# Another order for five short stretches of a one-layer decoder step, with the high-part products first in the merge

## The chip, the cores and the metric

The kernel runs on the 8 cores of one Trainium2 chip, each with its own share of the rows. Cores 0 to 3 are one die, 4 to 7 the other. The metric is the device time of one execution in microseconds, set by the slowest core. Engines: PE (TensorE matmul), PEld (its weight loads), DVE (VectorE), ACT (ScalarE), POOL (GpSimd), SP (SyncE, which here only issues DMAs).

## What is computed

One layer of a hybrid decoder in float32 for 512 prompt rows and 8 sample rows, width 1024:

```
h = h + 0.5 * rms_post1( SwiGLU_1( rms_pre1(h) ) )             # FFN 1, hidden width 2816
u = rms_m(h);  q,k,v of mixers A and B, gates gA gB = u @ w_in
oA = dilated sliding-window attention,  oB = stick-breaking attention
m = sigmoid(gA) * (oA @ p_a) + sigmoid(gB) * (oB @ p_b)
h = h + rms_post_m( m @ w_o )                                  # the merge
h = h + 0.5 * rms_post2( SwiGLU_2( rms_pre2(h) ) )             # FFN 2
```

rms(x) is x / sqrt(mean(x^2) + 1e-6) times a gain. The outputs are the rows of h and the new key and value rows of the caches.

## The kernel before

**Tiling.** A core computes FFN 1 and the keys and values for all 512 columns it needs (features on the partitions, tokens along the free dimension); from the gates on it works for its own 66 rows alone (64 prompt rows and 2 sample rows, `M`). There the rows are the stationary operand and the weights stream by in products of 512 columns.

**Three products for one.** Each float32 operand is split into a high part (`fp32r`, made by a copy) and a low part (what is left), and a product is the sum hi*hi, hi*lo, lo*hi (`product`, lines 1456, 1457, 1458). The splitting is work for the other engines: for each weight chunk of 1 MB (128 partitions x 2048 columns) ACT makes the high part (`hi`, line 628; from the chunk `qb0` on `tops`, line 630, in two halves, line 638), and POOL (line 571) the low part, which for two chunks and from `qb0` on is DVE's (`low`, line 976, in two halves, line 983).

**The stream.** All weights come in 96 chunks in a fixed order (`STREAM`): `u0, u1, ...` and `d0, ...` for FFN 1, then keys, values, queries, the gates `g0..g7`, `pa`, `pb0`, `pb1` and `wo0..wo3` for the merge, and `G`, `V`, `D` chunks for FFN 2 up to `G10, V10, D8, D9, D10`. SP issues one DMA for each (line 493) as soon as the raw buffer it goes to is free, that is when the chunk that was there has been split. High and low parts have three buffers each, so the split of a chunk waits until PE has used the chunk three places ahead of it (`wait_through`, line 444).

**Orders written by hand.** Each engine's program is a list in the order of the code, and semaphores tie the lists together. What the change touches is:

- FFN 1, DVE: `up_part` (line 1036) takes an up tile (1040), multiplies by the gate (1045), makes the high part of the hidden tile (1048) and its low part (1050). After the second up tile of a block, `add_down` (line 1056, rows at line 1063) adds the eight output tiles of the down product of the block before, `d{b}_0` to `d{b}_7`, to `f`. Their PSUM banks are 4 to 7, each used twice a block, so PE's fifth tile waits until DVE has read the first. The loop is at line 1067.
- Gates, PE: `gate_part(0, 0)`, the turned queries, `scores_a(0)`, `scores_a(1)` (dilated scores, line 1835), `gate_part(0, 1)`. The scores wait for DVE's copy of the turned queries (line 1176).
- Merge: PE multiplies by `pb0`, `pb1` (`last_pair`, 1815; `rows_part`, 1794), turns the merged rows by a product with the identity (`turn_m`, 1929; transposes have line 1648), and multiplies by `wo0` to `wo3`. ACT makes the high part of the turned rows (`top_of_m`, 899), DVE the low part (`low_m`, 1333). DVE's list there is `add_b(0)`, `low("wo0")`, `low_m(0)`, `low("wo1")`, `add_b(1)`, `low("wo2")`, `low_m(1)`, the halving of a gain row (1347), `low("wo3")`, `low("G0")`.
- Norms after the merge (site 0) and at the end (site 1): ACT squares the two halves of the rows with a running sum (914), DVE adds the two sums (1360), ACT takes the root (919), DVE multiplies by the gain (`under_gain`, 1355), inverts (1364) and adds to the rows (1368).
- Around the start of FFN 2, PE issues 9 products of ones (`keep_clock`, 1499), turns the new rows as DVE makes them, and waits for `low_u2` (1377, row at 1380) ahead of the first product with `G0`.
- The tail: ACT makes the high part of the last hidden tile (`turned_hidden`, row at 951) ahead of the one of `D10`; DVE the hidden tile (1403), `D9`, the low part of the hidden tile (1411), `D10`.

## Time and profile before

| | us |
|---|---|
| median of 3 runs | 652.76 (650.18 to 653.13) |
| the profiled execution, its own time | 652.81 |
| its span on the slowest core (core 3) | 651.0 |
| spans of cores 0 to 7 | 647.8, 646.8, 647.2, 651.0, 645.6, 650.6, 648.4, 645.9 |
| PE, DVE, ACT, POOL busy on core 3 | 634.2, 402.6, 284.0, 177.9 |

All trace times below are microseconds from the start of core 3's span, unless another core is named. The profiled execution took 1.8 us more than the span of its slowest core. A matmul's shown duration includes its way through the array: the next one starts sooner, so the pace is read from start to start.

### The profile page before, as it was taken

What the parts mean: (1) busy time and instruction counts of PE and PEld (TensorE: products, weight loads), DVE (VectorE), ACT (ScalarE), POOL (GpSimd) and SP (SyncE); (2) the same over time, 40 slices, a digit from 0 to 9 for tenths busy, and PEclk for the clock granted to TensorE, in tenths of its full rate; (3) what the DMA queues carried; (4) which work ended last, traced back from release to release, by engine and by line L of the source; (5) the groups of instructions that cost most, each with busy time, mean ns of one, the idle gap of its engine ahead of it and who ended that gap; (6) DMA issues with size and microseconds to landing.
All of it is one profiled execution on the core that took longest, in us unless ns stands there. A gap on an engine that the chain in (4) does not pass through costs nothing.

```text
span 651.0 us, 8696 instructions; the slowest of 8 cores (645.6 to 651.0 us)
## 1 busy us (share of the span) xinstructions
PE 634.2 (97%) x3566; PEld 510.6 (78%) x3566; DVE 402.6 (62%) x533; ACT 284.0 (44%) x344; POOL 177.9 (27%) x88
## 2 busy tenths in 40 slices
PE   8989999999999999999999999999999998999995
PEld 7778888887878788787889999999996654656573
DVE  5684242426262636353554499866769788899885
ACT  5732121131221212121211663584486667877783
POOL 0172535256353544444452410010410000000000
PEclk9989999999999999999999999999999999999999
DMA  7723232494413132222321132362499999999970
GB/s 200 209 73 122 73 121 71 144 317 180 130 65 129 66 113 82 100 94 86 109 72 62 68 124 95 113 212 73 147 310 268 325 342 333 344 346 343 331 277 17
DMA packets 20803, 108.83 MB, mean 167 GB/s; under 512 B 3584, under 2 KB 6658, under 8 KB 8666
## 3 DMA queue, kind: packets, MB, share of 16 engines
q1 hardware_dynamic: 19836, 105.50, 48.7%
q0 software_dynamic: 640, 2.10, 1.2%
q10 hardware_dynamic: 288, 0.68, 0.4%
q8 instruction: 28, 0.46, 0.3%
q14 instruction: 11, 0.09, 0.0%
HBM read 107.32 MB, written 0.95 MB: 166 GB/s over the span
## 4 chain that ended last, share of the span: by engine, by line
PE 84%; DVE 9%; DMA 3%; SPq 1%; ACT 1%; issue 1%; DVEq 1%
PE bank L1456 27%; PE bank L1458 26%; PE bank L1457 26%; DVE hid_lo L1050 3%; DMA raw<-w_stream 3%; DVE w_lo L983 2%; SPq L501 1%; DVE x_up L1045 1%; DVE x_up L1040 1%; PE bank L1697 1%; PE bank L1582 1%; DVE f L1063 1%; DVE rinv L1026 1%; SPq L504 0%; DVEq L974 0%
## 5 line engine op out<-in xcount | busy, mean ns | idle before, releaser
L571 POOL TENSOR_TENSOR w_lo<-raw,w_hi 128x1024 fp32r<-128x1024 f32 x64 | 158.8, 2504 | 202.1 <-ACT w_hi L628 202.1
L1456 PE MATMUL bank<-u_hi,w_hi 128*128 128x512 f32 (+2 forms) x464 | 167.9, 362 | 3.0 <-DVE sg L1033 2.4
L1457 PE MATMUL bank<-u_lo,w_hi 128*128 128x512 f32 (+2 forms) x464 | 166.7, 359 | 0.0
L1458 PE MATMUL bank<-u_hi,w_lo 128*128 128x512 f32 (+2 forms) x464 | 166.6, 359 | 0.0
L628 ACT ACTIVATE w_hi<-raw 128x2048 fp32r<-128x2048 f32 x34 | 65.3, 1921 | 191.9 <-PE bank L1458 121.1
L983 DVE TENSOR_TENSOR w_lo<-raw,w_hi 128x1024 fp32r<-128x1024 f32 x88 | 103.3, 1218 | 16.0 <-ACT w_hi L638 15.8
L638 ACT ACTIVATE w_hi<-raw 128x1024 fp32r<-128x1024 f32 x88 | 88.2, 1055 | 35.3 <-PE bank L1458 35.1
L1456 PEld LDWEIGHTS bank<-u_hi,w_hi 128*128 128x128 f32 x464 | 87.9, 189 | 17.1 <-issue 3.4
L1457 PEld LDWEIGHTS bank<-u_lo,w_hi 128*128 128x128 f32 x464 | 88.1, 190 | 12.8
L1458 PEld LDWEIGHTS bank<-u_hi,w_lo 128*128 128x128 f32 x464 | 88.0, 190 | 12.7
L1456 PE MATMUL bank<-hid_hi,w_hi 128*128 128x512 f32 (+1 forms) x192 | 72.1, 376 | 1.4 <-DVE f L1063 1.4
L1040 DVE TENSOR_TENSOR x_up<-bank,rinv 128x512 f32<-128x512 f32 (+1 forms) x24 | 15.5, 646 | 90.3 <-PE bank L1458 90.3
L1458 PE MATMUL bank<-hid_hi,w_lo 128*128 128x512 f32 (+1 forms) x192 | 71.3, 372 | 0.0
L1457 PE MATMUL bank<-hid_lo,w_hi 128*128 128x512 f32 (+1 forms) x192 | 71.3, 372 | 0.0
L1456 PE MATMUL bank<-w_hi,u_hi 128*128 128x256 f32 (+2 forms) x200 | 66.6, 333 | 0.9 <-DVE u_lo L1380 0.9
L1458 PE MATMUL bank<-w_hi,u_lo 128*128 128x256 f32 (+2 forms) x200 | 66.1, 330 | 0.0
L1457 PE MATMUL bank<-w_lo,u_hi 128*128 128x256 f32 (+2 forms) x200 | 65.9, 330 | 0.0
L1063 DVE TENSOR_TENSOR f<-f,bank 128x512 f32<-128x512 f32 (+1 forms) x80 | 50.3, 657 | 24.6 <-PE bank L1458 24.3
L1033 DVE TENSOR_TENSOR sg<-bank,rinv 128x512 f32<-128x512 f32 (+1 forms) x24 | 15.5, 646 | 57.6 <-PE bank L1458 57.5
L1050 DVE TENSOR_TENSOR hid_lo<-x_up,hid_hi 128x512 fp32r<-128x512 f32 (+1 forms) x24 | 44.3, 1845 | 1.8
L685 ACT ACTIVATE sg<-sg 128x512 f32<-128x512 f32 (+1 forms) x24 | 14.2, 592 | 68.3 <-DVE sg L1033 68.3
L1456 PEld LDWEIGHTS bank<-hid_hi,w_hi 128*128 128x128 f32 x192 | 36.2, 188 | 10.0 <-DVE f L1063 3.9
(255 smaller groups left out, 829.8 us busy)
## 6 DMA issues: line engine op xcount, KB each, us to landing
raw<-w_stream SPq DMA_DIRECT2D x78, 1024.0 KB, 10.5
raw_lane<-w_stream SPq DMA_DIRECT2D x5, 1024.0 KB, 17.9
raw_value<-w_stream SPq DMA_DIRECT2D x4, 1024.0 KB, 20.7
raw_late<-w_stream SPq DMA_DIRECT2D x3, 1024.0 KB, 19.4
raw_last<-w_stream SPq DMA_DIRECT2D x3, 1024.0 KB, 21.3
h<-x_t SPq DMA_DIRECT2D x3, 512.0 KB, 9.4
raw<-w_stream SPq DMA_DIRECT2D x6, 256.0 KB, 10.7
raw_once<-w_stream SPq DMA_DIRECT2D x1, 1024.0 KB, 10.4
```

Source lines behind the costliest of these rows:

```text
L571: done = pool.tensor_tensor(w_lo[:, i % HL, cols], w_raw(STREAM[i])[:, cols], w_hi[:, i % HL, cols].bitcast(F32), ALU.subtract)
L628: act.activation(w_hi[:, i % HL, :], w_raw(STREAM[i]), ACT.Copy).then_inc(hi_made, 1)
L638: act.activation(w_hi[:, i % HL, cols], w_raw(c)[:, cols], ACT.Copy).then_inc(hi_made, 1)
L685: act.activation(x, x, ACT.Silu).then_inc(sg_made, 1)
L983: dve.tensor_tensor(w_lo[:, i % HL, cols], w_raw(c)[:, cols], w_hi[:, i % HL, cols].bitcast(F32), ALU.subtract).then_inc(low_made, 1)
L1033: dve.tensor_tensor(x, bank_of(result)[:, 0:x.shape[1]], rinv[:, columns(g)], ALU.mult).then_inc(read_of(result), 1)
L1040: dve.tensor_tensor(x, bank_of(result)[:, 0:x.shape[1]], rinv[:, columns(g)], ALU.mult).then_inc(read_of(result), 1)
L1050: dve.tensor_tensor(hid_lo[where], x, hid_hi[where].bitcast(F32), ALU.subtract).then_inc(hid_made, 1)
L1063: dve.tensor_tensor(f[:, t, at], f[:, t, at], src, ALU.add).then_inc(read_of(result), 1)
L1456: pe.matmul(out, a_hi, x_hi, start=first, stop=False)
L1457: pe.matmul(out, a_hi, x_lo, start=False, stop=False)
L1458: return pe.matmul(out, a_lo, x_hi, start=False, stop=last)
```

## The change

Nothing is added to or taken from the products, the splits of weights or the DMAs; besides the order, one small DVE addition becomes the bias of ACT's root, one DVE halving of a gain row becomes a factor under the root (`SITE`), and 5 products of ones are added.

```
-START_FILL, MERGE_FILL = 24, 9
+START_FILL, MERGE_FILL, TURN_FILLS = 24, 9, (1, 4)
+SITE = (1.0, 4.0)
...
+        def wait_top(eng, chunk):
+            eng.wait_ge(hi_made, TAIL0 - PIECED + 2 * (AT[chunk] - TAIL0) + 2)
...
             # ACT
-            tops("pb1")
+            tops("pb1", (0,))
             wait_read(act, "so_b")
             act.activation(o_b_hi[:], o_b[:], ACT.Copy).then_inc(o_top, 1)
+            tops("pb1", (1,))
...
             tops("wo2")
+            tops("wo3", (0,))
             top_of_m(1)
-            tops("wo3")
+            tops("wo3", (1,))
...
-            def root_of_sum(count):
-                act.wait_ge(out_sum, count)
-                act.activation(stat[0:M, 25:26], stat[0:M, 24:25], ACT.Sqrt, bias=eps[0:M, 0:1],
-                               scale=1.0 / D).then_inc(root2_made, 1)
+            def root_of_sum(site):
+                act.wait_ge(out_sum, site + 1)
+                act.wait_ge(out_sq, 3 * site + 2)
+                act.activation(stat[0:M, 25:26], stat[0:M, 23:24], ACT.Sqrt, bias=stat[0:M, 24:25],
+                               scale=SITE[site] / D).then_inc(root2_made, 1)
...
+                if b != UPS - 1:
+                    tops(STREAM[i])
                 if STREAM[i] == f"D{BLK - 1}":
                     turned_hidden(UPS - 1)
-                if b != UPS - 1:
-                    tops(STREAM[i])
...
             # DVE
                 dve.tensor_copy(hid_hi[where], x)
+                if meanwhile:
+                    meanwhile()
                 drain()
...
-                gate_up(2 * b + 3)
-                for t in range(KD):
+                gate_up(2 * b + 3, meanwhile=lambda: add_down(f"d{b}_0", 0, slice(None), first=b == 0))
+                for t in range(1, KD):
                     add_down(f"d{b}_{t}", t, slice(None), first=b == 0)
...
+            low("wo0", (0,))
             add_b(0)
-            low("wo0")
+            low("wo0", (1,))
             low_m(0)
             low("wo1")
             add_b(1)
-            low("wo2")
+            low("wo2", (0,))
             low_m(1)
+            low("wo2", (1,))
+            low("wo3")
+            low("G0", (0,))
             dve.wait_ge(gain_rows_ready, 16)
-            dve.tensor_scalar(gain_rows[:, 1, :], gain_rows[:, 1, :], 0.5, None, ALU.mult)
-            for c in ("wo3", "G0"):
-                low(c)
...
             def inverse_of(site, meanwhile):
-                dve.wait_ge(out_sq, 3 * site + 2)
-                dve.tensor_tensor(stat[0:M, 24:25], stat[0:M, 22:23], stat[0:M, 23:24], ALU.add).then_inc(out_sum, 1)
+                dve.wait_ge(out_sq, 3 * site + 1)
+                dve.tensor_scalar(stat[0:M, 24:25], stat[0:M, 22:23], SITE[site] / D, SITE[site] * EPS, ALU.mult,
+                                  ALU.add).then_inc(out_sum, 1)
                 meanwhile()
...
                 low_u2(r)
+            low("G0", (1,))
             low("G1")
...
+                if b == UPS - 1:
+                    low(STREAM[i], (0,))
                 if b == UPS - 1 and ends_block(done, "G"):
                     hidden(b)
...
                 if b == UPS - 1:
-                    low(STREAM[i])
+                    low(STREAM[i], (1,))
...
             # PE: last_pair runs `between` after half of its last part; was ahead of that part
+                        rows_part(results, chunk, 2, x_hi, x_lo, k0 + 2 * e, first and e == 0, e == 1, only=r,
+                                  between=between if (r, e) == (1, 1) else None)
+            def tops_first(result, chunk, kw, cols, x_hi, x_lo, k0, first, last, wait_x, low_early=False):
+                top, low = parts(chunk, kw)
+                out = begin(result) if first else bank_of(result)
+                out = out[0:M, 0:cols.stop - cols.start]
+                wait_top(pe, chunk)
+                for k in range(kw):
+                    pe.matmul(out, x_hi[:, k0 + k, :], top[:, k, cols], start=first and k == 0, stop=False)
+                def with_low(end_here):
+                    wait_split(chunk)
+                    for k in range(kw):
+                        mm = pe.matmul(out, x_hi[:, k0 + k, :], low[:, k, cols], start=False,
+                                       stop=end_here and k == kw - 1)
+                    return mm
+                if low_early:
+                    with_low(False)
+                wait_x()
+                for k in range(kw):
+                    mm = pe.matmul(out, x_lo[:, k0 + k, :], top[:, k, cols], start=False,
+                                   stop=last and low_early and k == kw - 1)
+                if not low_early:
+                    mm = with_low(last)
...
-            scores_a(0)
-            scores_a(1)
-            gate_part(0, 1)
+            def all_scores_a():
+                scores_a(0)
+                scores_a(1)
+            gate_part(0, 1, between=all_scores_a)
...
-            wait_read(pe, "mt_0")
-            rows_part(("wo_0", "wo_1"), "wo0", 2, mt_hi, mt_lo, 0, True, False)
-            rows_part(("wo_0", "wo_1"), "wo1", 2, mt_hi, mt_lo, 2, False, False, only=0)
+            def merge_part(c, r):
+                if r == 0 and c % 2 == 0:
+                    pe.wait_ge(mt_top, c // 2 + 1)
+                mm = tops_first(f"wo_{r}", f"wo{c}", 2, slice(r * N, (r + 1) * N), mt_hi, mt_lo, 2 * c, c == 0, c == 3,
+                                lambda: wait_read(pe, f"mt_{c // 2}"), low_early=c == 0)
...
+            merge_part(0, 0)
+            merge_part(0, 1)
+            merge_part(1, 0)
             turn_m(1)
-            rows_part(("wo_0", "wo_1"), "wo1", 2, mt_hi, mt_lo, 2, False, False, only=1)
-            wait_read(pe, "mt_1")
-            last_pair(("wo_0", "wo_1"), ("wo2", "wo3"), mt_hi, mt_lo, 4)
+            merge_part(1, 1)
+            for c in (2, 3):
+                merge_part(c, 0)
+                merge_part(c, 1)
             keep_clock(bank_of("mt_0"), MERGE_FILL)
             for r in range(2):
                 pe.wait_ge(ho_made, r + 1)
                 turn_rows(f"ot_{r}", h_o[:, r * N:(r + 1) * N], 4)
+                keep_clock(bank_of("mt_0"), TURN_FILLS[r])
+            def first_up_part(chunk, result, e):
+                if result == "Ug0":
+                    pe.wait_ge(u2_top, e + 1)
+                mm = tops_first(result, chunk, 4, slice(0, N), u2_hi, u2_lo, 4 * e, e == 0, e == 1,
+                                lambda: pe.wait_ge(u2_split, e + 1))
...
+                        if b == 0 and (kind, e) != ("V", 1):
+                            first_up_part(f"{kind}{2 * b + e}", result, e)
+                            continue
```

## Rows read from the trace of the kernel before

**Rows 1.** PE's waits over the span: us in total, times, longest us.

```profile
PE bank L1456 <- DVE w_lo L983: 2.2, 2, 1.3
PE bank L1456 <- DVE f L1063: 1.4, 6, 0.4
...
PE bank L1456 <- DVE mt_lo L1336: 1.0, 2, 0.8
PE bank L1456 <- DVE u_lo L1380: 0.9, 1, 0.9
...
PE bank L1761 <- DVE q_a L1176: 0.5, 1, 0.5
```

**Rows 2.** Timeline of DVE, POOL and PE around FFN 1's block ends at 158 and 225.

```profile
157.48 0.43 DVE L1048 CAST hid_hi<-x_up 128x512 fp32r<-128x512 f32 x1
157.93 5.21 POOL L571 TENSOR_TENSOR w_lo<-raw,w_hi 128x1024 fp32r<-128x1024 f32 x2 [5.66 <-ACT w_hi L628]
157.98 2.90 DVE L1050 TENSOR_TENSOR hid_lo<-x_up,hid_hi 128x512 fp32r<-128x512 f32 x1
160.81 3.11 DVE L1063 TENSOR_TENSOR f<-f,bank 128x512 f32<-128x512 f32 x5
...
160.72 0.39 PE L1457 MATMUL bank<-hid_lo,w_hi 128*128 128x512 f32 x1
160.95 0.39 PE L1458 MATMUL bank<-hid_hi,w_lo 128*128 128x512 f32 x1
161.54 0.50 PE L1456 MATMUL bank<-hid_hi,w_hi 128*128 128x512 f32 x1 [0.20 <-DVE f L1063]
161.87 0.39 PE L1457 MATMUL bank<-hid_lo,w_hi 128*128 128x512 f32 x1
...
224.22 5.41 POOL L571 TENSOR_TENSOR w_lo<-raw,w_hi 128x1024 fp32r<-128x1024 f32 x2 [5.66 <-ACT w_hi L628]
224.63 2.73 DVE L1050 TENSOR_TENSOR hid_lo<-x_up,hid_hi 128x512 fp32r<-128x512 f32 x1
```

**Rows 3.** Timeline of PE in the merge and at the start of FFN 2.

```profile
531.48 0.45 PE L1456 MATMUL bank<-w_hi,mt_hi 128*66 128x512 f32 x1 [0.77 <-DVE mt_lo L1336]
540.61 0.45 PE L1456 MATMUL bank<-w_hi,mt_hi 128*66 128x512 f32 x1 [1.28 <-DVE w_lo L983]
549.44 0.45 PE L1456 MATMUL bank<-w_hi,u_hi 128*66 128x512 f32 x1 [0.87 <-DVE u_lo L1380]
553.77 0.46 PE L1456 MATMUL bank<-w_hi,u_hi 128*66 128x512 f32 x1
```

**Rows 4.** Windows, 544 to 557, core 3, then core 4: busy, PEclk, DMA share, GB/s.

```profile
544.00:557.00 13.00, 11.48 (x57) 7.44 (x56) 10.30 (x16) 9.19 (x15) 0.00 (x0) 0.87 1.00 335
544.00:557.00 13.00, 11.97 (x54) 7.01 (x55) 11.49 (x15) 11.70 (x16) 0.00 (x0) 1.00 0.99 308
```

**Rows 5.** The same view of core 3 in the middle of FFN 2.

```profile
570.00:600.00 30.00, 30.00 (x135) 17.89 (x134) 27.22 (x27) 23.00 (x26) 0.00 (x0) 1.00 0.99 344
```

**Rows 6.** The load of D10: its issue on SP, and the tile view's time to landing.

```profile
610.74 0.33 SPq L493 DMA_DIRECT2D raw_value<-w_stream  x1
...
DMA to landing us min/median/max: 23.1/23.1/23.1
```

**Rows 7.** Timeline of ACT, DVE and PE at the end.

```profile
637.01 0.28 ACT L951 ACTIVATE hid_hi<-bank 128x132 fp32r<-128x132 f32 x1 [1.92 <-PE bank L1648]
637.18 2.00 ACT L638 ACTIVATE w_hi<-raw_value 128x1024 fp32r<-128x1024 f32 x2
638.19 0.28 DVE L1411 TENSOR_TENSOR hid_lo<-bank,hid_hi 128x132 fp32r<-128x132 f32 x1
638.39 2.35 DVE L983 TENSOR_TENSOR w_lo<-raw_value,w_hi 128x1024 fp32r<-128x1024 f32 x2
640.89 0.41 PE L1456 MATMUL bank<-w_hi,hid_hi 128*66 128x512 f32 x1 [0.96 <-DVE w_lo L983]
646.00 0.16 DVE L1360 TENSOR_TENSOR stat<-stat 66x1 f32<-66x1 f32 x1 [2.10 <-ACT gates L914]
```

More of the change, by code:

```diff
@@ L628, in hi, with tops @@
                 act.activation(w_hi[:, i % HL, :], w_raw(STREAM[i]), ACT.Copy).then_inc(hi_made, 1)
-            def tops(c):
+            def tops(c, halves=range(2)):
                 i = AT[c]
@@ L635, in tops @@
                 wait_raw(act, c)
-                for part in range(2):
+                for part in halves:
                     cols = slice(part * CH // 2, (part + 1) * CH // 2)
@@ L925, in _ @@
             squares(("wo_0", "wo_1"))
-            root_of_sum(1)
+            root_of_sum(0)
             tops("G1")
@@ L968, in _ @@
             squares(("D_0", "D_1"))
-            root_of_sum(2)
+            root_of_sum(1)
         @block.vector
@@ L974, in drain, with low @@
                 dve.drain()
-            def low(c):
+            def low(c, halves=range(2)):
                 i = AT[c]
-                for part in range(2):
+                for part in halves:
                     cols = slice(part * CH // 2, (part + 1) * CH // 2)
@@ L1034, in gate_part, with up_part @@
                                   ALU.mult).then_inc(read_of(result), 1)
-            def up_part(j, g=None):
+            def up_part(j, g=None, meanwhile=None):
                 result = up_result(j, "u", g)
@@ L1048, in up_part, with gate_up @@
                 dve.tensor_copy(hid_hi[where], x)
+                if meanwhile:
+                    meanwhile()
                 drain()
                 dve.tensor_tensor(hid_lo[where], x, hid_hi[where].bitcast(F32), ALU.subtract).then_inc(hid_made, 1)
-            def gate_up(j, g=None):
+            def gate_up(j, g=None, meanwhile=None):
                 gate_part(j, g)
-                up_part(j, g)
+                up_part(j, g, meanwhile)
             def add_down(result, t, at, first=False):
@@ L1424, in _ @@
                     low_hidden(b)
-                elif ends_block(done, "V"):
+                elif b < UPS - 1 and ends_block(done, "V"):
                     hidden(b)
                 if b == UPS - 1:
-                    low(STREAM[i])
+                    low(STREAM[i], (1,))
             result = ("D_0", "D_1")
@@ L1818, in last_pair @@
                     for e, chunk in enumerate(pair):
-                        if between and r == 1 and e == 1:
-                            between()
                         if awaited and r == 0 and e == 1:
                             wait_read(pe, awaited)
-                        rows_part(results, chunk, 2, x_hi, x_lo, k0 + 2 * e, first and e == 0, e == 1, only=r)
+                        rows_part(results, chunk, 2, x_hi, x_lo, k0 + 2 * e, first and e == 0, e == 1, only=r,
[21 more added lines that the diff above has]
+                    mm = with_low(last)
+                if last:
+                    end(mm, result)
+                return mm
             def gate_part(c, e, between=None):
@@ L1933, in _ @@
             last_pair(("pb_0", "pb_1"), ("pb0", "pb1"), o_b_hi, o_b_lo, 0, first=True, between=lambda: turn_m(0))
-            wait_read(pe, "mt_0")
-            rows_part(("wo_0", "wo_1"), "wo0", 2, mt_hi, mt_lo, 0, True, False)
-            rows_part(("wo_0", "wo_1"), "wo1", 2, mt_hi, mt_lo, 2, False, False, only=0)
+            def merge_part(c, r):
[3 more added lines that the diff above has]
+                                lambda: wait_read(pe, f"mt_{c // 2}"), low_early=c == 0)
+                if r and c < 3:
+                    mm.then_inc(part_used, 1)
+            merge_part(0, 0)
+            merge_part(0, 1)
+            merge_part(1, 0)
             turn_m(1)
-            rows_part(("wo_0", "wo_1"), "wo1", 2, mt_hi, mt_lo, 2, False, False, only=1)
-            wait_read(pe, "mt_1")
-            last_pair(("wo_0", "wo_1"), ("wo2", "wo3"), mt_hi, mt_lo, 4)
+            merge_part(1, 1)
+            for c in (2, 3):
+                merge_part(c, 0)
+                merge_part(c, 1)
             keep_clock(bank_of("mt_0"), MERGE_FILL)
@@ L1945, in _ @@
                 turn_rows(f"ot_{r}", h_o[:, r * N:(r + 1) * N], 4)
+                keep_clock(bank_of("mt_0"), TURN_FILLS[r])
[4 more added lines that the diff above has]
+                                lambda: pe.wait_ge(u2_split, e + 1))
+                if e == 0:
+                    mm.then_inc(part_used, 1)
             def up_rows(kind, b):
```

## The prediction, made before the change was run

> **What bounds the kernel now.** The run's own time is 652.81 us, its slowest core's span 651.0, so 1.8 us lie outside the span; the median of the runs is 652.76, the same. I read the page, then the table of PE's waits, then the timeline around each wait, then the windows of the last 180 us, and last the loads. PE works 97% of the span, so the kernel ends when PE's list ends, and what can be gained by order alone is PE's idle time. The waits name it [rows 1]: six waits for `f` in FFN 1, two for the split of a weight chunk (1.3 in the merge, 0.96 in the tail), two for `mt_lo`, one for `u_lo`, one for `q_a`. The reader should see that these sum to under 7 us, and that every one of them is a wait for DVE. Behind PE stands a second limit that no wait of PE shows: in FFN 2 the DMA engines are busy 0.99 of the time at 344 GB/s [rows 5]. A chunk of 1.049 MB then takes 3.05 us to come, while PE takes 12 products of 0.23 us (pace from [rows 2], 160.72 to 160.95), 2.75 us, to use it. PE lives off a lead that shrinks by 0.3 us a chunk. What remains of it at the end decides this case.
>
> **The sum along PE, on core 3.**
>
> *FFN 1.* The gap ahead of the fifth down tile is 0.59 us (160.95 to 161.54) and the next 0.33, where the pace is 0.23 [rows 2]: 0.46 lost, five times; the block at 228 loses 0.66, as its wait is 0.4 instead of 0.2 [rows 1]. That is 3.0 us. After the change DVE adds the first tile at 157.98, right after the high part ends. That tile's six products start at about 155.7 and are through by 157.3, so DVE does not wait there. The addition takes 0.62 (five in 3.11 [rows 2]), so PE's bank is free at 158.65, 2.5 us before PE asks. Next in danger is the sixth tile, which needs the second addition. It follows `hid_lo`, which must then end by about 161.8, since PE wants the bank at 161.18 + 6 * 0.23 = 162.56. `hid_lo` now takes 2.90 because POOL's subtraction began 0.05 us earlier [rows 2]: it ends at 160.88, about 0.5 after POOL's first of two instructions would (5.21 for both). If it begins 0.65 later it still begins within that first instruction and should end at the same 160.9. The block at 225 is a trial of that: there `hid_lo` began 0.41 after POOL and took 2.73, so it waited for the same end. `hid_made` is wanted a whole block later and comes no later. Bounds: 0 if the stall goes to the sixth tile, 3.0 if not; I take 3.0.
>
> *Dilated scores.* PE waits 0.54 for the copy of the queries [rows 1]; with its slow start I count 0.65. Half of a gate part (6 * 0.23 = 1.4 us) now lies in that wait. The scores come up to 0.8 later, and with them DVE's bias and softmax; their next use on PE comes after `ss` and gate 1, some 10 us later. Bounds 0 and 0.65; I take 0.65.
>
> *Last chunk, merge and norm.* The edits here go together. ACT makes `o_b`'s high part between the halves of `pb1`, so DVE's list is 0.65 ahead at `add_b(0)`, and the first half of `low("wo0")` fits in. The turn of `m` moves three products later. The high part of the turned rows then comes as PE finishes `pb`, and the first merge product starts at 530.3, not 531.48 [rows 3]; the two products with the weights' low part hide DVE's `low_m(0)`. `add_b(1)` on DVE gains only 0.1 us, so PE, now early, waits some 0.45 for the second turn: a new stall. The wait of 1.28 at `wo3` goes [rows 3], as `wo3` is split 0.7 earlier (the halving is gone, and ACT has one half ready) and its low part is wanted last. Old waits 0.18 + 0.77 + 0.25 + 1.28, less 0.45 new, with some 0.3 of slow starts saved: the merge ends 2.4 earlier. The addition of 0.16 [rows 7] leaves the norm, but DVE's `under_gain(1)` (0.6) is longer than ACT's root (0.29) beside it, so only its issue time of 0.08 goes, twice. Five fills at 0.24 (9 took 2.17) are 1.2 us; the first lies in the wait for the second turn, the four in the wait of 0.87 for `u_lo` [rows 3]. They end about when the low part does, so starting on the high part brings 0.1, not 0.9; if the cover were gone they would cost 0.4. Start of FFN 2: 2.5 to 2.6 earlier.
>
> *Clock.* From 549.44 to 553.77 PE issues 12 products [rows 3], 4.33 us for 2.75, after it had idled at the two turns and at `u_lo`. The granted clock of the stretch is 0.87 on core 3 and 1.00 on core 4 [rows 4]: here PE fell to the 1.2 GHz level, there not. With the merge's stalls gone and fills between the turns I expect 2.4 GHz throughout: 1.5 us, with bounds 0 and 1.58.
>
> *Given back.* `low("G0")`'s second half now stands behind `low_u2`. DVE has 1.2 + 3 * 2.35 us of splits (pace from [rows 7]) before `V1` is ready, 8.3 us and its start; PE gets there after 36 products, 8.3 us. I count 0.5 of a new wait. The whole stretch: 2.5 + 1.5 - 0.5 = 3.5 to 3.6.
>
> *Tail.* Now ACT makes the hidden tile's high part first and waits for its turn till 637.01, so `D10`'s high part starts at 637.18 though PE freed the buffer at about 635.5; DVE splits all of `D9`, then all of `D10` [rows 7]. With `D10` first and halves around the hidden tile, DVE would be done at about 639.6, not 640.74, and PE's wait of 0.96 (1.1 with its restart) goes: 1.2 us. Bounds 0 and 1.3.
>
> PE's sum is 3.0 + 0.65 + 3.55 + 1.2 + 0.08 = 8.5 us: a time of 644.3.
>
> **The load limit.** `D10` is issued at 610.74 and lands 23.1 later, at 633.84 [rows 6]. ACT first takes it at 637.18 [rows 7], so 3.3 us of lead are left. The loads' queue is full, so edits after the queue filled (the scores, the merge) cannot move this landing; FFN 1's 3.0 can, as every buffer the stream then waits for is freed by PE's work after it. So `D10` lands at 630.84. From landing to PE the new order needs: ACT's two halves 2.00, the hidden tile's high part 0.28, its low part on DVE 0.28, the last half of the split 1.2 (2.35 for two) [rows 7], and some 0.15 of hand-overs: 3.9. PE's first product with `D10` can start at 634.75, where PE's own sum would have it at 640.89 - 8.4 = 632.5. The load limit is the later one. It stands 6.15 before the 640.89 of [rows 7]; with 0.08 in the last norm, 6.2. From 652.8: **646.5**. In short, FFN 1 and the tail count; scores, merge and clock mostly turn into waiting for weights.
>
> At this place a page speaks against the forecast. The Trainium skill (HBM Reference, Specifications) gives a core about 358 GB/s with both cores of a pair reading, 425 alone. My estimate from 358 is 2.93 us a chunk, 3.5 us over the last 30 chunks, and then PE's sum would decide. The 344 at a share of 0.99 [rows 5] speaks against it here.
>
> **The rivals.**
>
> *The lead suffices.* If the stream ran ahead by more than FFN 1's 3.0, for instance because earlier splits keep the queue fuller between 470 and 540, PE's sum would hold: 644.3. Against it: a load that waits 23 us in the queue [rows 6] is not short of buffers. Chance 0.20.
>
> *FFN 1's stall only moves* to the sixth tile or stays. Then the landing stays at 633.84, PE starts `D10` at 637.75, 3.1 earlier than now: 649.6. For it: the margin is under 1 us per block. Chance 0.10.
>
> *Slower: `hid_lo` loses its place to POOL.* Moved 0.65 later, it might get through only after POOL's second instruction, at about 163.1 + 0.55 = 163.7. The second tile is then added at 164.3 where PE wants it at 162.56: 1.8 lost per block instead of 0.46, over six blocks 8 us, and the landing is late by as much. From the 649.6 of the rival above, 657.6 to 658. It decides once `hid_lo` ends after 161.8. Against it stand the two rows of [rows 2] where DVE got through between POOL's two. Chance 0.04.
> The Trainium skill (SBUF — State Buffer, Who interferes with whom) says that of POOL and a DVE instruction with two SBUF inputs, the one issued second waits for the whole of the other. That is the mechanism of this rival, and 2.90 for `hid_lo` under POOL agrees with it.
>
> *The fills do not hold the clock.* PE's sum is then 645.8, still ahead of the load limit: 646.5 as well. It shows in the granted clock alone and has no chance of its own.
>
> **How the numbers follow.** The forecast has 0.62, the lead 0.20, the moved stall 0.10, POOL 0.04, and 0.04 are left for about no change. Half a per cent, about what a measurement of this kernel can tell from no change, is 3.3 us: faster means below 649.5. The forecast and the lead are faster, and the better part of the moved stall's spread by 0.03; so 0.85 faster, 0.11 the same, 0.04 slower. The range goes down to 643.3 (the lead, with 1 us more from slow starts that I left out) and up to 649.4: the forecast with half of FFN 1's gain (648.0) and a fall to 1.2 GHz in the tail, whose new waits for `D9` and `D10` come close together (up to 7 products at 0.2 more each, 1.4). It leaves out the moved stall, POOL and no change: 0.18. The forecast's own range is 645.2 to 649.4.
>
> **What would show it.** FFN 1: PE's wait for `f` is gone and `hid_lo` takes about 2.25. Scores: no wait for `q_a`. Merge: a new wait for `m_tok` of about 0.45, none for `mt_lo` or `wo3`. Clock: 1.00 in the merge on all cores. Load limit: in the last 8 chunks ACT waits for DMA on the slowest core, and `D10`'s first product starts 3.9 after its landing, some 3 us earlier than before. I am wrong if ACT does not wait for DMA there (then the first rival), or if PE still waits on `f` or on the tile after it (then the second or the third).

## The result and the profile after

The changed kernel takes 645.85 us, the median of 4 runs (645.32 to 646.44), where the kernel before takes 652.8: a ratio of 0.990, 95% interval 0.9875 to 0.9924. The profiled execution took 646.44. Its spans on cores 0 to 7 are 638.6, 643.6, 644.6, 638.7, 640.9, 641.9, 641.3 and 638.1, so the slowest core is now core 2, and three cores are 6 us ahead of it. In some executions of either kernel the cores of a die run several per cent longer at a lower granted clock, and the times and ratios here go by the other executions. The lines below are core 2's where nothing else is said.

First the table of PE's waits over the span, which answers to [rows 1]: us in total, times, longest.

```profile
PE bank L1475 <- DVE sg L1044: 3.3, 1, 3.3
PE bank L1521 <- DVE ones L1005: 1.1, 1, 1.1
PE bank L1475 <- DVE w_lo L994: 1.0, 2, 0.6
PE bank L1475 <- DVE hid_lo L1428: 0.4, 1, 0.4
PE bank L1667 <- DVE h_o L1384: 0.4, 1, 0.4
PE bank L1667 <- DVE m_tok L1344: 0.3, 1, 0.3
```

The waits for `f`, `mt_lo`, `u_lo` and `q_a` are gone, and the new one for `m_tok` is there, with 0.3 where some 0.45 was forecast. `sg` and `ones` belong to the first 35 us. The timeline of DVE and POOL at the block end that [rows 2] showed reads now:

```profile
157.72 0.43 DVE L1059 CAST hid_hi<-x_up 128x512 fp32r<-128x512 f32 x1
158.07 0.68 DVE L1076 TENSOR_TENSOR f<-f,bank 128x512 f32<-128x512 f32 x1
158.18 5.22 POOL L578 TENSOR_TENSOR w_lo<-raw,w_hi 128x1024 fp32r<-128x1024 f32 x2 [5.66 <-ACT w_hi L635]
158.84 2.29 DVE L1063 TENSOR_TENSOR hid_lo<-x_up,hid_hi 128x512 fp32r<-128x512 f32 x1
161.05 0.68 DVE L1076 TENSOR_TENSOR f<-f,bank 128x512 f32<-128x512 f32 x1
```

The first addition stands where the low part stood, and the low part, begun 0.66 after POOL's pair instead of 0.05, takes 2.29 instead of 2.90: it ends at 161.13, half-way through the pair, as before. PE's rows with a wait between 524 and 556, beside [rows 3], and the windows of [rows 4] and [rows 5]:

```profile
531.59 0.46 PE L1667 MATMUL bank<-ident,m_tok 66*128 66x66 f32 x4 [0.32 <-DVE m_tok L1344]
541.47 0.46 PE L1667 MATMUL bank<-ident,h_o 66*128 66x66 f32 x4 [0.39 <-DVE h_o L1384]
552.35 0.41 PE L1475 MATMUL bank<-w_hi,u_hi 128*66 128x512 f32 x1 [0.47 <-DVE w_lo L994]
```

```profile
544.00:557.00 13.00, 12.53 (x56) 7.08 (x54) 12.91 (x13) 12.23 (x15) 0.00 (x0) 1.00 0.99 327
570.00:600.00 30.00, 30.00 (x138) 17.97 (x137) 26.08 (x26) 22.80 (x26) 0.00 (x0) 1.00 1.00 348
```

The third column from the right is the granted clock: 1.00, the 2.4 GHz level. From 544 to 557 all eight cores have it; in the kernel before four of the eight (0, 3, 5 and 6) showed 0.87 there. The last three waits are short, and the wait at 552.35 is the one for `V1`. Then what ACT waited for between 600 and 640, and the tail's timeline with the load of D10 (issue on SP, time to landing of this load alone):

```profile
ACT w_hi L645 <- DMA raw<-w_stream: 3.5, 5, 1.3
ACT w_hi L645 <- DMA raw_lane<-w_stream: 1.8, 1, 1.8
ACT w_hi L645 <- DMA raw_value<-w_stream: 1.6, 2, 1.2
ACT w_hi L645 <- DMA raw_late<-w_stream: 1.1, 1, 1.1
ACT w_hi L645 <- DMA raw_last<-w_stream: 0.5, 1, 0.5
```

```profile
605.04 0.33 SPq L500 DMA_DIRECT2D raw_value<-w_stream  x1
...
DMA to landing us min/median/max: 25.3/25.3/25.3
```

```profile
630.39 2.01 ACT L645 ACTIVATE w_hi<-raw_value 128x1024 fp32r<-128x1024 f32 x2 [0.38 <-DMA raw_value<-w_stream]
630.71 1.21 DVE L994 TENSOR_TENSOR w_lo<-raw,w_hi 128x1024 fp32r<-128x1024 f32 x1
631.85 1.21 DVE L994 TENSOR_TENSOR w_lo<-raw_value,w_hi 128x1024 fp32r<-128x1024 f32 x1
632.30 0.26 ACT L962 ACTIVATE hid_hi<-bank 128x132 fp32r<-128x132 f32 x1
632.98 0.28 DVE L1428 TENSOR_TENSOR hid_lo<-bank,hid_hi 128x132 fp32r<-128x132 f32 x1
633.19 1.21 DVE L994 TENSOR_TENSOR w_lo<-raw_value,w_hi 128x1024 fp32r<-128x1024 f32 x1
634.54 0.42 PE L1475 MATMUL bank<-w_hi,hid_hi 128*66 128x512 f32 x1 [0.57 <-DVE w_lo L994]
```

ACT, which on core 3 of the kernel before waits only for PE in this stretch, now waits 8.5 us for the loads. D10 lands at 630.31, ACT takes it 0.08 later, and PE begins with it 4.23 after the landing. The second limit has come up to the first.

**Where the time went, by stretches.** One execution differs from the next in its first 80 us, by 4 us from core to core. So the table starts at a fixed instruction, DVE's fifth low part of a hidden tile (81.83 on core 3 before, 82.07 on core 2 after). Its columns are us from there to the end of DVE's split of `pb0`, from there to the end of its split of `G2`, and from there to the end of the span, each from the least to the greatest of the cores. All these profiles have the granted clock at 1.00 between 60 and 530; cores 6 and 7 of the third are left out, which had 0.85 between 60 and 230.

```
kernel          to pb0          pb0 to G2      G2 to the end
before          438.8 to 439.7  37.8 to 39.6   90.2 to 90.8
after           434.8 to 436.0  36.1 to 36.6   88.3 to 92.6
no_ffn1         438.1 to 439.7  36.1 to 37.3   88.3 to 91.9
no_merge        434.8 to 436.0  37.8 to 39.1   89.1 to 91.1
no_tail         435.0 to 436.0  36.1 to 36.5   89.5 to 91.8
light_loads     435.0 to 435.9  36.1 to 37.5   88.3 to 88.4
high_first_2    434.9 to 436.0  36.1 to 36.8   87.7 to 90.8
```

The first column gains 3.75 (439.65 on core 3 before, 435.9 on most cores after). For the other two, the changed kernel's core 0, where PE waits for nothing from 560 on, is the measure (36.16 + 88.33 = 124.5). Beside it core 4 of the kernel before gains the least, 3.6 (37.83 + 90.27 = 128.1), and core 3 gains 5.0 (38.76 + 90.75 = 129.5). Together that is 8.8 for core 3. But the last column spreads over 4.3 us after the change, where it spread over 0.6: five of the eight cores wait there for weights, which costs core 2 1.8 us and core 1 4.3. So of the 6 us by which core 2 is behind cores 0, 3 and 7, some 4 arose ahead of the fixed instruction (82.07 beside 77.7 to 78.2) and 2 behind it.

### The profile page after: what moved, and what is told of

It reads as the page before. It is cut to its first block, busy times and chain, and to the rows that moved or that the text cites. A ratio compares the mean times of both kernels' runs of the same rounds, so it can differ in the third digit from the quotient of the medians.

```text
span 644.6 us, 8721 instructions; the slowest of 8 cores (638.1 to 644.6 us)
## 1 busy us (share of the span) xinstructions
PE 632.3 (98%) x3576; PEld 511.3 (79%) x3576; DVE 397.3 (62%) x532; ACT 283.8 (44%) x344; POOL 178.0 (28%) x88
## 4 chain that ended last, share of the span: by engine, by line
PE 72%; DMA 16%; DVE 5%; SPq 2%; ACT 2%; issue 1%; DVEq 1%; ACTq 0%
PE bank L1475 23%; PE bank L1476 23%; PE bank L1477 23%; DMA raw_last<-w_stream 8%; DMA raw<-w_stream 5%; DVE w_lo L994 3%; DMA ka_t<-k_a 3%; SPq L508 1%; ACT w_hi L645 1%; PE bank L1716 1%; PE bank L1601 1%; DVE rinv L1037 1%; DVEq L985 0%; PE bank L1667 0%; SPq L511 0%
## 5 line engine op out<-in xcount | busy, mean ns | idle before, releaser
L645 ACT ACTIVATE w_hi<-raw 128x1024 fp32r<-128x1024 f32 x88 | 88.3, 1055 | 35.3 <-PE bank L1477 27.2
L1475 PE MATMUL bank<-w_hi,u_hi 128*128 128x256 f32 (+2 forms) x188 | 61.4, 326 | 0.5 <-DVE w_lo L994 0.5
L1477 PE MATMUL bank<-w_hi,u_lo 128*128 128x256 f32 (+2 forms) x188 | 60.6, 322 | 0.0
L1476 PE MATMUL bank<-w_lo,u_hi 128*128 128x256 f32 (+2 forms) x188 | 60.6, 322 | 0.0
L1063 DVE TENSOR_TENSOR hid_lo<-x_up,hid_hi 128x512 fp32r<-128x512 f32 (+1 forms) x24 | 40.6, 1692 | 1.9
## 6 DMA issues: line engine op xcount, KB each, us to landing
raw_last<-w_stream SPq DMA_DIRECT2D x3, 1024.0 KB, 25.4
```

The costliest lines, as they stand in the source:

```text
L645: act.activation(w_hi[:, i % HL, cols], w_raw(c)[:, cols], ACT.Copy).then_inc(hi_made, 1)
L1063: dve.tensor_tensor(hid_lo[where], x, hid_hi[where].bitcast(F32), ALU.subtract).then_inc(hid_made, 1)
L1475: pe.matmul(out, a_hi, x_hi, start=first, stop=False)
L1476: pe.matmul(out, a_hi, x_lo, start=False, stop=False)
L1477: return pe.matmul(out, a_lo, x_hi, start=False, stop=last)
```

## The experiments

Each kernel was run in five rounds beside the kernel before, and the ratio is to it, with its 95% interval in brackets. Two theories stand against each other. **L**: the time is PE's list until the lead of the loads is used up, and then the landing of the last chunk. **P**: PE's list alone.

### Without the edit of FFN 1 (no_ffn1)

```
-                gate_up(2 * b + 3, meanwhile=lambda: add_down(f"d{b}_0", 0, slice(None), first=b == 0))
-                for t in range(1, KD):
+                gate_up(2 * b + 3)
+                for t in range(KD):
```

> The changed kernel with FFN 1's edit undone: all eight additions stand behind the low part of the hidden tile again. Theory L (PE's list sets the pace until the loads' lead is used up, then the landing of the last chunk sets the end): the six stalls of 0.46 to 0.66 us come back, every load is issued and lands 3.0 us later, so 645.9 + 3.0 = 648.9 us. Theory P (PE's list alone sets the end, each saved wait counts in full): 648.9 too. If the stall had only moved to the next tile: 645.9. In the trace PE waits for f six times, 1.4 us in all, or not.

Measured: 0.9959 [0.9938, 0.9979], so this edit is worth 0.6% of the 1.0%. PE's wait for `f` on core 0, and PE's first product with D10 there, which lands 25.4 after its issue at 607.48:

```profile
PE bank L1475 <- DVE f L1076: 1.4, 6, 0.4
```

```profile
637.16 0.43 PE L1475 MATMUL bank<-w_hi,hid_hi 128*66 128x512 f32 x1 [0.41 <-DVE w_lo L994]
```

The six waits are back as in [rows 1]. In the table the first column is 439.1 on most cores, 3.2 above the changed kernel's 435.9; the 0.6 that is left to the kernel before is the edit of the dilated scores. From the fixed instruction D10 lands at 552.1 to 552.3 on the two cores with the longest waits for loads, as on core 3 before (552.0), and at 547.5 to 549.2 on the five such cores of the changed kernel. So the landing moved with FFN 1's gain, as the forecast had it. The mean of cores 0 to 5 moved by 2.4 (550.1 here, 547.7 in the changed kernel), with some 4 us from core to core in either.

### Without last chunk, merge, norms, first products and products of ones (no_merge)

```
-            def merge_part(c, r):
...
+            wait_read(pe, "mt_0")
+            rows_part(("wo_0", "wo_1"), "wo0", 2, mt_hi, mt_lo, 0, True, False)
...
```

> The changed kernel with the last chunk, the merge, both norms, the first products of FFN 2 and the fills as before; FFN 1, the scores and the tail stay changed. PE's list grows by 2.0 us where its clock stays up after the merge, by 3.6 where it falls. Theory L: on the slowest core PE waits some 2.0 us for weights at the end anyway, so 645.9 to 647.5 us, and the landing of the last chunk moves by under 0.3. Theory P: 647.9 to 649.5.

Measured: 0.9942 [0.9916, 0.9967], 0.4% above the changed kernel's 0.990, or 2.7 us. The intervals overlap, so the time alone does not tell L's 0 to 1.6 from P's 2.0 to 3.6. Granted clock of 544 to 557 on cores 3 and 1:

```profile
544.00:557.00 13.00, 13.00 (x53) 7.57 (x52) 10.57 (x11) 11.00 (x14) 0.00 (x0) 0.92 1.00 345
...
544.00:557.00 13.00, 12.24 (x53) 7.12 (x54) 11.70 (x14) 12.02 (x16) 0.00 (x0) 1.00 1.00 340
```

Two of eight cores (0 and 3) fell below 1.00 there. By the table the edits are worth 2.5 on a core whose clock did not fall (37.81 + 89.12 = 126.9 on core 5) and 4.0 on one where it fell (38.80 + 89.66 = 128.5 on core 0). But core 2, with the clock up, took 0.5 longer than core 0 from the fixed instruction to the end, since PE waited 1.6 there for loads. Over this stretch the slowest core takes 564.96, 1.5 more than in the changed kernel (563.49), and the mean of the eight is 1.8 more (563.59 for 561.82). So of a price of 2.5 to 4.0, some 1.5 to 1.8 shows in the profiles: about half was kept, where the forecast had "scores, merge and clock mostly turn into waiting". It is one profile of each kernel, and L's upper end and P's lower one are only 0.4 apart. D10 lands at 550.6 and 549.7 on the two cores that wait longest, where it is 547.5 to 549.2 on the five of the changed kernel; the mean of all eight is 548.5 for 547.5.

### Without the edit of the tail (no_tail)

```
+                if STREAM[i] == f"D{BLK - 1}":
+                    turned_hidden(UPS - 1)
                 if b != UPS - 1:
                     tops(STREAM[i])
...
-                    low(STREAM[i], (1,))
+                    low(STREAM[i])
```

> The changed kernel with the tail's edit undone: the last hidden tile's high part ahead of D10's, D9 and D10 each split whole. Theory L: ACT takes D10 0.5 us after it lands and DVE is done with it 0.5 us later than now, 646.4 us. Theory P: the wait of 1.2 us comes back in full, 647.1.

Measured: 0.9907 [0.987, 0.9943]; L's 646.4 and P's 647.1 (0.9902 and 0.9913) both lie inside, so the time tells nothing. The tail's timeline on core 3, where D10 was issued at 603.24 and landed 26.2 later, at 629.46:

```profile
630.37 0.29 ACT L962 ACTIVATE hid_hi<-bank 128x132 fp32r<-128x132 f32 x1 [1.21 <-PE bank L1665]
630.54 2.00 ACT L645 ACTIVATE w_hi<-raw_value 128x1024 fp32r<-128x1024 f32 x2
631.75 2.35 DVE L994 TENSOR_TENSOR w_lo<-raw_value,w_hi 128x1024 fp32r<-128x1024 f32 x2
634.25 0.41 PE L1473 MATMUL bank<-w_hi,hid_hi 128*66 128x512 f32 x1 [0.96 <-DVE w_lo L994]
```

In the old order PE's first product with D10 comes 4.8 after the landing on this core, which is bound by loads; in the new one it comes 4.23 after it on core 2. On a core that isn't bound the edit is worth 89.45 - 88.33 = 1.1 (third column), where 1.2 was forecast. So on these cores the tail brings half as much under the load limit as it brings to PE's list.

### Less to load (light_loads)

```
+                part = slice(0, CH // 2 if STREAM[n] in ("V5", "D3", "G6", "G7", "V6", "D5") else CH)
-                sp.dma_start(w_raw(STREAM[n]), w_stream[n]).then_inc(raw_in[RAW_AT[n]], 16)
+                sp.dma_start(w_raw(STREAM[n])[:, part], w_stream[n][:, part]).then_inc(raw_in[RAW_AT[n]], 16)
```

> The changed kernel, but of six chunks in the middle of FFN 2 (V5, D3, G6, G7, V6, D5) only half is loaded; the other half of their buffers keeps old weights, so the second feed-forward is computed with other weights. 3.1 MB less, some 9 us less of loading, and nothing else changes. Theory L: the last chunk lands some 9 us earlier, ACT no longer waits for DMA at the end, and PE's own list decides: 643.9 us, 2.0 less. Theory P: 645.9, as loads don't set the end.

Measured: 643.9 (0.9872 [0.9847, 0.9896]), L's number. P's 645.9 is a ratio of 0.9894, just inside the interval, so the profile has to decide. What ACT's splits waited for from 600 to 640 on core 7, the slowest:

```profile
ACT w_hi L646 <- PE bank L1478: 5.7, 8, 0.8
```

No wait for a DMA is left on this core. On cores 2 and 3 ACT still waits 1.8 and 1.0 for one load, but from 560 on PE waits for nothing on any core. The third column of the table is 88.3 to 88.4 on all eight cores, which is what the three cores of the changed kernel show where PE waited 0.2 us or not at all (88.3, 88.3, 88.5). From the fixed instruction to the end the slowest core takes 561.23, where it took 563.49. This is the run that shows the load limit: PE's program is the same, only the bytes are fewer, and 2 us go. A core of the changed kernel loses up to 4.3 us to it.

### The products of ones, and single parts

The next seven ran on a chip that granted less clock: in every profile there cores 4 to 7 have 0.88 to 0.93 in FFN 2, and all cores some 0.95 in the first 60. The times are longer, those of the kernel before too, so only ratios are compared, and stretches on cores 0 to 3, whose clock is 0.99 or 1.00 from 230 on in all but only_ffn1.

Without the five products of ones after the turns (no_turn_fills):

```
-START_FILL, MERGE_FILL, TURN_FILLS = 24, 9, (1, 4)
+START_FILL, MERGE_FILL, TURN_FILLS = 24, 9, (0, 0)
```

> The changed kernel without the five products of ones after the two turns. If they hold TensorE's clock, the granted clock of the stretch 540 to 557 is below 1.00 on one core at least (the run with the merge undone showed 0.90 on two of eight), and if they do nothing it is 1.00 on all. The time: theory L 645.9, the same as with them, as the landing of D10 does not depend on it; theory P 645.9 where the clock stays, and up to 1.5 us more, 647.4, where it falls on the slowest core.

Measured: 0.9901 [0.9879, 0.9923]. The windows of 545 to 557 on core 3, and for comparison the same of only_ffn1 (below), which has the old merge:

```profile
545.00:557.00 12.00, 11.12 (x47) 6.20 (x48) 11.76 (x14) 11.29 (x15) 0.00 (x0) 1.00 1.00 341
```

```profile
545.00:557.00 12.00, 10.47 (x53) 6.87 (x52) 9.26 (x17) 8.23 (x14) 0.00 (x0) 0.86 1.00 328
```

Without the five products of ones the clock is 1.00 on all eight cores, with the old merge 0.86 on six of eight. So the merge's shorter waits were enough to hold the clock in this profile, together with the nine products of ones that both kernels have, and the five cost nothing that can be measured. With the five in place the clock is not at 1.00 on every core of this chip: after_again (below) has 0.81 and 0.89 on cores 6 and 7 from 540 to 545 and from 545 to 550, and 1.00 on the other six. What lowers it there is not shown.

The edit of FFN 1 alone (only_ffn1), with the lines of no_ffn1 the other way round in the kernel before:

> The kernel before with one edit alone: in FFN 1 the addition of the first output tile of a block stands ahead of the low part of the hidden tile. No waiting for weights bounds the end of the kernel before, so theory L (the time is PE's list until the lead of the loads is used up, then the landing of the last chunk) and theory P (PE's list alone) both expect 3.0 us less: a ratio of 0.9954, 649.8 us beside 652.8. PE's waits show no f. The rival, that the idle time of FFN 1 is found again further on, expects a ratio of 1.000.

Measured: 0.997 [0.9953, 0.9986], so not the rival's 1.000; the 0.9954 expected lies at the interval's lower end. The mean of all eight spans, over the runs compared, falls by 2.7 us (657.1 to 654.4), that of cores 0 to 3 by 3.05; the slowest core is one of cores 4 to 7. So the 3 us are there on cores 0 to 3; whether the slowest core shows less of them isn't settled by this interval.

Last chunk to first products alone (only_merge):

```
-                gate_up(2 * b + 3, meanwhile=lambda: add_down(f"d{b}_0", 0, slice(None), first=b == 0))
+                gate_up(2 * b + 3)
...
-            gate_part(0, 1, between=all_scores_a)
+            scores_a(0)
+            scores_a(1)
+            gate_part(0, 1)
...
-                    low(STREAM[i], (1,))
+                    low(STREAM[i])
```

> The changed kernel with the edits of FFN 1, of the dilated scores and of the tail undone, so that the last chunk, the merge, its norm, the first products of FFN 2 and the added products of ones are what is left of the change. Theory P: 3.5 us less than before, 649.3. Theory L: in the old order of the tail PE's first product with D10 comes 4.6 to 4.8 after its landing (the run with only the tail undone), and the landing stays where it is before (633.85 on core 3), so at most 2.4 us less, 650.4; in the profile ACT waits for the landing of D8 to D10 on the slowest core, and D10's first product comes 4.6 to 4.8 after the landing, where it is 7.0 before.

Measured: 0.9935 [0.9916, 0.9953], so P's 0.9946 and not L's 0.9963. Both are right on one half of this chip. On core 1, at a clock of 1.00, D10 lands at 639.45 and its first product is here:

```profile
644.13 0.42 PE L1473 MATMUL bank<-w_hi,hid_hi 128*66 128x512 f32 x1 [0.96 <-DVE w_lo L994]
```

That is 4.7 after the landing, as L said, and PE waits 1.7 to 3.0 us on cores 0 to 3 from 560 on. On core 5, the slowest, at 0.90, the product comes 7.2 after its landing: there the loads keep their lead over a slower PE, and PE's list decides. So on this chip the slowest core tests P, and cores 0 to 3 test L.

### Versions that go further

The tail by chunks (by_chunk_tail):

```
-            last_pair(("D_0", "D_1"), (f"D{BLK - 2}", f"D{BLK - 1}"), hid_hi2, hid_lo2, 2 * (BLK - 2),
-                      awaited=f"hh{UPS - 1}")
+            rows_part(("D_0", "D_1"), f"D{BLK - 2}", 2, hid_hi2, hid_lo2, 2 * (BLK - 2), False, False)
+            wait_read(pe, f"hh{UPS - 1}")
+            rows_part(("D_0", "D_1"), f"D{BLK - 1}", 2, hid_hi2, hid_lo2, 2 * (BLK - 1), False, True)
```

> The changed kernel with the last 24 products in another order: both halves of the columns with D9, then both with D10, where the changed kernel takes D9 and D10 for the first half and then for the second. Theory L: on a core where ACT waits for D10's landing, PE's idle 0.7 us ahead of its first product with D10 is filled by the second half of D9, and 12 products instead of 18 follow that product: 0.75 us less, 645.1. Theory P: PE has nothing to wait for there, so no difference, 645.9. A rival: the square of the first half of the columns now ends too late and the norm takes 0.7 us back, 645.9 as well, which the profile tells by an idle time of DVE ahead of the last addition.

Measured: 0.9894 [0.9873, 0.9915], not to be told from 0.990. The profile is clearer. In the changed kernel the end comes 14.1 to 14.3 after D10's landing on the five cores bound by loads; here 13.1 to 13.6 on cores 0 to 3, all bound by loads, so some 0.8 less, and PE's waits from 560 on end with one at 634.41 on core 0, while D10 lands at 635.40. The 0.75 is there where the loads bind, too little for the measure of the time.

The changed kernel once more on that chip (after_again):

> The changed kernel once more, as the measure for the other kernels on this chip. A ratio of 0.990 to the kernel before (0.9875 to 0.9924 when it was first timed), and, by theory L, ACT waiting for the landing of the last chunks and PE's first product with D10 4.2 after its landing on the slowest core.

Measured: 0.9906 [0.9888, 0.9924]. Two windows of 600 to 640, core 0 and core 4:

```profile
600.00:640.00 40.00, 37.35 (x186) 22.81 (x185) 32.35 (x33) 27.94 (x33) 0.00 (x0) 1.00 0.81 270
...
600.00:640.00 40.00, 40.00 (x199) 26.54 (x198) 33.51 (x34) 29.51 (x34) 0.00 (x0) 0.91 0.79 267
```

At 1.00 PE is idle for 2.65 of the 40 us, and D10's first product comes 4.06 after the landing; at 0.91 PE never waits, and it comes 7.97 after. The expectation of 4.2 on the slowest core missed here, as the slowest core is one of the four with less clock.

The dilated scores undone (no_scores), the lines of only_merge's second part:

> The changed kernel with the dilated scores back ahead of the second half of the gate part. PE waits about 0.5 for q_a again. Theory P: 0.65 us more, 646.5, a ratio of 0.991. Theory L: the loads' queue fills later than this place, so the landing of D10 stays and the time with it: 645.9, a ratio of 0.990. The mean of the eight spans, which moves with the cores that are not bound by loads too, is 0 to 0.65 above the changed kernel's.

Measured: 0.9903 [0.9885, 0.9922], no difference in the time. The wait of 0.5 is back on core 0:

```profile
PE bank L1780 <- DVE q_a L1189: 0.5, 1, 0.5
```

The mean of the eight spans is 0.74 above after_again's, from five and four runs; it is in line with the 0.6 above, but no more than that, since cores 0 to 3 alone give 1.6 and cores 4 to 7 none.

All chunks of FFN 2 with the high part first (high_first):

```
-                        if b == 0 and (kind, e) != ("V", 1):
-                            first_up_part(f"{kind}{2 * b + e}", result, e)
-                            continue
-                        pe.wait_ge(u2_split, e + 1)
-                        rows_part((result,), f"{kind}{2 * b + e}", 4, u2_hi, u2_lo, 4 * e, e == 0, e == 1)
+                        first_up_part(f"{kind}{2 * b + e}", result, e)
...
                 wait_read(pe, f"hh{n // 2}")
-                rows_part(("D_0", "D_1"), f"D{n}", 2, hid_hi2, hid_lo2, 2 * n, n == 0, False, only=only)
+                for r in range(2):
+                    if only in (None, r):
+                        mm = tops_first(f"D_{r}", f"D{n}", 2, slice(r * N, (r + 1) * N), hid_hi2, hid_lo2, 2 * n,
+                                        n == 0, n == BLK - 1, lambda: None)
...
```

> The changed kernel with all products of FFN 2 in the order that the change brought to the merge: in each chunk (and each half of the columns of a D chunk) first the products with the weights' high part, last those with their low part, and D9 whole ahead of D10. PE can then begin a chunk some 1.3 us sooner after its landing, as it need not wait for DVE's split. Theory L: PE's idle time after 610 on the slowest core (0.57, 0.14 and 0.73 in the profile of the changed kernel, more on other cores) goes, 1.0 to 1.5 us less, 644.4 to 644.9, a ratio of 0.988. Theory P: the time is PE's list and this order changes nothing, 645.9, a ratio of 0.990. A rival: the three buffers of high and low parts come free later within a chunk, as its last product is no sooner, ACT and DVE start their next split no sooner, and the idle time only moves to the products with the low part: 645.9 less the 0.75 of D9 ahead of D10, 645.1.

Measured: 0.9876 [0.9856, 0.9895], 0.3% under after_again, but the intervals overlap. The profile says that L's reasoning failed: core 2 at 1.00 still waits in FFN 2, and for something else than either side named.

```profile
PE bank L1851 <- DVE hid_lo L1428: 4.2, 3, 1.7
PE bank L1475 <- DVE w_lo L994: 0.2, 1, 0.2
PE bank L1851 <- ACT w_hi L645: 0.2, 1, 0.2
```

The wait for the weights' low part is nearly gone (waits of PE from 560 on); in its place PE waits for the hidden tile's low part, which DVE makes only after the splits that stand ahead of it in its list. The end comes 13.35 to 13.5 after D10's landing, no sooner than with by_chunk_tail.

The same with that wait moved (high_first_2):

```
-                wait_read(pe, f"hh{n // 2}")
+                pe.wait_ge(hid2_top, n // 2 + 1)
...
-                                        n == 0, n == BLK - 1, lambda: None)
+                                        n == 0, n == BLK - 1, lambda: wait_read(pe, f"hh{n // 2}"), low_early=True)
```

> The run high_first with one wait moved: in each D chunk PE waits for the hidden tile's high part (ACT) ahead of the first product and for its low part (DVE) only ahead of the products that read it, which now come last. In high_first PE's idle time had gone to that low part: 4.2 us in three waits after 560 on core 2, the longest 1.7, with no wait left between the last of them and the end. Theory L: on cores whose ACT waits for D10's landing the four products that now stand ahead of the wait (0.9 us) come out of each, 2 us or less are left of the 4.2, and the end comes 12.5 to 12.8 after the landing of D10, where it came 13.35 to 13.5 after it in high_first and 14.1 to 14.3 in the changed kernel. The time: 0.7 us less than high_first, a ratio of 0.9865 beside its 0.9876. The rival, that the split of the D chunks comes just as late as the hidden tile's low part: 13.4 again, and the waits stand at w_lo with 3 to 4 us.

Measured, on a chip without the lower clock: a ratio of 0.9903 [0.9865, 0.9942], with L's 0.9865 at its lower end. The times compared are 645.33 to 646.96, those of the changed kernel 645.32 to 646.44: the same. The waits for the hidden tile's low part are gone (on five cores PE waits 0.2 to 0.7 for the tile itself), and core 6, the slowest, has one wait in all of FFN 2:

```profile
PE bank L1475 <- DVE w_lo L994: 0.6, 1, 0.6
```

Yet the end still comes 13.1 to 13.6 after the landing of D10, as the rival had it, though not for its reason, which was 3 to 4 us of waits at `w_lo` (0 to 1.5 here). The third column is 0.8 less than in the changed kernel in the mean of the cores (89.2, 90.0), and the time doesn't show it: core 6 is last because it reached the fixed instruction at 82.27, 4 us after four of the others. What is left between the cores now comes from the first 80 us as much as from FFN 2. None of these versions is shown to beat the changed kernel.

## Why the prediction was right

The forecast was 646.5, the load limit, with 0.62; the time is 645.85. By its own steps:

**PE's sum** was 8.5. By the stretches it is 8.8, core 3 of the kernel before against core 0 after: FFN 1 3.2 for 3.0, the scores 0.6 for 0.65, the whole merge stretch 3.9 for 3.55 (2.5 on a core whose clock hadn't fallen), the tail 1.1 for 1.2. (The terms named for the merge add up to 2.33 rather than 2.4, and 30 chunks at 0.12 to 3.6 rather than 3.5; neither changes the forecast.) `hid_lo` took 2.29 where 2.25 was named and ended at the same point of POOL's pair. The rival of the moved stall, 649.6, and the slower one, 658, are out: no wait for `f` or for the tile after it is left. The Trainium skill (SBUF — State Buffer, Who interferes with whom) makes the port pair that DVE shares with POOL an exclusive lock, held for a whole instruction by the engine that issues first; the trace agrees, with POOL's two instructions counted singly: `hid_lo`, issued into the first, ended at 161.13, just past the middle of 158.18 to 163.40.

**The load limit.** The forecast gave back to the loads 2.2 of the 8.4 that PE's sum brings up to D10, and core 2 gave back 2.0 to 2.2: it ran 562.55 from the fixed instruction, where cores 0, 3 and 7 ran 560.33 to 560.57. D10 landed at 630.31 for 630.84. From landing to PE it took 4.23 for 3.9. That term was mis-sized by 0.3: the sum ran over ACT's halves, but DVE was still in D9's second half until 631.92 and came to D10's first half only at 631.85, so that the hidden tile's low part began at 632.98 and not at 632.6. The two errors have opposite signs, so the start of D10's products came within 0.2 of the forecast's 634.75 partly by luck. The new wait for `V1` was 0.63 (its product at 552.35 started 0.86 after the one before, at a pace of 0.23) for 0.5.

**Which cores.** The forecast spoke of one slowest core. The limit is met on five of eight; on cores 0 and 7, and but for 0.2 us on core 3, the rival "the lead suffices" is what happened, with spans of 638.1 to 638.7. At 0.20 it was a rival for the whole; it holds for cores that don't set the time. What it would be worth for all, 643.9, light_loads measured beside the 644.3 forecast. That the slowest core again starts late (82.07 at the fixed instruction, 81.83 before) is chance: core 1 loses 4.3 to the loads and still ends 1.0 earlier, as it was 1.9 ahead there. By the prediction's estimate from the 358 GB/s of the Trainium skill (HBM Reference, Specifications) that rival would have come out; the trace has 348 at a share of 1.00.

**Steps that missed.** That scores, merge and clock "mostly turn into waiting for weights" was too strong as far as the profiles show: without the merge edits the slowest core ends 1.5 later from the fixed instruction on and the mean of the cores 1.8, about half of their price. That the merge cannot move D10's landing is not borne out either: in no_merge the mean landing is 1.0 later. And the five products of ones were given a part in holding the clock; without them it stayed at 1.00. What stays open is why the landing moves with the merge, or whether that 1.0 is only the spread between profiles, and what each of the merge's edits brings alone, since they were undone only together.

## What to carry to other kernels

When two limits lie 2 us apart, cost every edit by both: what it takes off the busy engine's list, and how much sooner the last transfer lands. Here the edit of FFN 1 gave about its 3 us to both, while those of the merge and of the tail, later in the program, gave about half of theirs. To find out which limit binds, load fewer bytes and keep the program, as light_loads did with half of six chunks: no other run here told it as plainly. And compare stretches from a fixed instruction on, since the first microseconds can differ more from core to core than the edit is worth.

## What was not expected of the hardware

In light_loads, whose half chunks are half as long on each partition, the window 570 to 600 shows a DMA share of 1.00 like the changed kernel's, but 311 GB/s in place of 348:

```profile
570.00:600.00 30.00, 30.00 (x138) 17.97 (x137) 26.50 (x26) 23.26 (x26) 0.00 (x0) 1.00 1.00 311
```

A share of 1.00 is thus no measure of the rate. And core 2 of the changed kernel, after it had idled 3.31 for `sg`, ran 34 to 40 at a granted clock of 0.72, with products 0.43 apart from 36 to 39 (the 1.2 GHz level), while core 0, with a wait of 0.3 at the same place, kept 1.00:

```profile
34.00:40.00 6.00, 5.43 (x17) 4.37 (x18) 5.58 (x9) 4.72 (x4) 3.56 (x3) 0.72 0.23 97
...
34.00:40.00 6.00, 6.00 (x28) 4.95 (x27) 5.75 (x6) 3.22 (x3) 5.23 (x2) 1.00 0.49 175
```
